# A hybrid attention block on eight cores: the first loads move between two queues, and one VectorE step changes place

## The chip, the cores and the metric

The kernel runs on all 8 cores of one Trainium2 chip. Every core runs the same program on its own 256 rows of the sequence; the cores do not talk to each other. The metric is device time in microseconds (us), that of the slowest core. A core has TensorE (matmuls), VectorE (DVE in the rows), ScalarE (ACT), GpSimd (POOL) and SyncE (SP), each with its own order of instructions, and 16 DMA engines that carry all its transfers. A queue name with a small q (SPq, ACTq) stands for the issuing of transfers.

## The reference

```
h      = RMSNorm_pre(x)                       # x: 2048 x 1024, float32
proj   = h @ W_in                             # q, k, v, z of A and of B, merge gates
y_A    = ChunkedRelBiasAttn(q_A, k_A, v_A) * silu(z_A)        # 8 heads, 9 chunks of 64
y_B    = SlidingWindowGQA_ALiBi_Sinks(q_B, k_B, v_B) * silu(z_B)
m      = sigmoid(g_A) * (y_A @ W_A) + sigmoid(g_B) * (y_B @ W_B)
out    = x + RMSNorm_post(m @ W_out)

# in branch A
dist = arange(CHUNK)[:, None] + A_LEFT_CHUNKS * CHUNK - arange(A_BAND)[None, :]
idx  = clip(dist, -REL_CLIP, REL_CLIP) + REL_CLIP
scores = scores + rel_bias[:, idx]            # rel_bias: 8 heads x 513
```

## The kernel before

A core holds 256 rows of its own and a halo of 512 rows before them, so x comes as a slab of 768 columns, transposed, in eight tiles of 128 x 768 (`xt`, 384 KB each; the first tile also in two halves of 192 KB), and a second time as rows in six tiles (`x_sq`, 512 KB each) for the squares of the norm. The weights come as 58 units of 128 x 1024 (512 KB). To keep float32 accuracy, each weight unit and each x tile is split into a high part, written by ScalarE, and a low part, the rest, written by VectorE; TensorE makes three matmuls of each product: high x high, high x low, low x high.

The order of work is written out by hand for every engine. There are no pools and no planner; semaphores are the only coupling.

The start. GpSimd writes a tile of ones, and TensorE runs 10 warm-up matmuls on it (`keep_busy(WARM)`, L1019). Then come the values of branch A (units 0 to 3), one x tile after the other. For the first x tile, TensorE takes the slab's halves one after the other (L1036, L1039, L1042, three matmuls each, with a filler of two matmuls between the halves). For the tiles 1 to 3, all six row tiles are done with the high parts (L1054), then with the low weights (L1057), then with the low x (L1060). The later tiles go through `three` (L871 to L873). Ahead of the last three row tiles of x's eighth tile, TensorE makes two matmuls with diagonals of the row scales (L1069); VectorE builds those diagonals (L755) from `rstd`, which needs the squares of all six `x_sq` tiles (ScalarE, L345; then L749 on VectorE and a power on GpSimd).

What feeds the start. SyncE issues, in this order: the first half of weight unit 0, the first half of x's first tile, its second half, x's second tile, the rest of unit 0, unit 1 in halves between x's third and fourth tiles, and so on to x's eighth tile, the six `x_sq` tiles, and the units 4 to 57. ScalarE first issues the table of small constants (`small`: the norm's weights and others, 128 rows of 84 bytes) and the relative-position line (`rel_raw`, 8 rows of 513 numbers, 16 KB). Then it splits: `x_high` (L341) waits for `small`, for the first half (`x_first`), then for the second (`x_full[0]`), then for each further tile. VectorE's `x_low` follows each of them.

The relative-position line is read by VectorE alone, in two copies behind its last x tile (L741, L742). They build `rel_row`, which ScalarE stores to HBM, spreads over 128 rows and reads back as the bias much later.

In the attention stage there are eight steps. In step i VectorE runs, among others, `inverse(i)` (L653, L655, L657: the reciprocals of the softmax sums, spread out for a transpose), `p_turned(i)` and the low splits of two weight units (L525). TensorE waits for `inverse(i)` in `turn_rest(i)` before the matmuls of L967. In the last step, i = 7, the split of unit 42 stands ahead of `inverse(7)`; unit 42 is the first of the merge units, which TensorE takes after the last `values_of`.

Of the kernel before, what the change touches and what calls it, by code (L numbers as in the profile page):

```python
# [24 lines left out]
P = 128  # L25
# [10 lines left out]
SLAB = HALO + OWN  # L36
HALF_SLAB = SLAB // 2
# [38 lines left out]
def build_program(nc):  # L76
    def dram(name, shape, kind="ExternalInput"):
        return nc.dram_tensor(name, shape, F32, kind=kind).ap()

    xt_in = dram("xt", (KT, P, SLAB))  # L80
# [4 lines left out]
    rel_in = dram("rel", (NH, REL))  # L85
# [5 lines left out]
    with ExitStack() as ctx:  # L91
        def sb(name, shape, dt=F32):
            at = -(-nc.sbuf_base // 32) * 32
            return ctx.enter_context(nc.sbuf_tensor(name, shape, dt)), at

        def over(name, shape, at, dt=F32):
            return nc.alloc_sbuf_tensor_at(name, shape, dt, offset=at)

        def sem(name):
            return ctx.enter_context(nc.semaphore(name))  # L100
# [9 lines left out]
        xt, xt_at = sb("xt_raw", [P, KT, SLAB])  # L110
# [38 lines left out]
        rel_raw = over("rel_raw", [NH, REL], yT_at)  # L149
# [33 lines left out]
        def as_f32(ap):  # L183
            return ap.bitcast(F32)
# [12 lines left out]
        small_full, rel_full, rel_built, rel_stored, rel_spread, bias_full, bias_ready = \  # L197
            [sem(n) for n in ("small_full", "rel_full", "rel_built", "rel_stored", "rel_spread", "bias_full", "bias_ready")]
        x_full = [sem(f"x_full{k}") for k in range(KT)]
# [30 lines left out]

        BIAS_OPS = len(MOVED) + TH + 2

        block = ctx.enter_context(nc.Block())

        @block.sync
        def _(sp):
            def load_w(u):
                if u >= RAW_SLOTS:

                    sp.wait_ge(lo_ready, u - RAW_SLOTS + 1)  # L240
                sp.dma_start(w_raw[:, u % RAW_SLOTS, :], w_in[u]).then_inc(raw_full[u % RAW_SLOTS], 16)

            def load_x(k):
                sp.dma_start(xt[:, k, :], xt_in[k]).then_inc(x_full[k], 16)


            def halves(region):

                flat = region.rearrange("p n -> (p n)").rearrange("(i p n) -> i p n", i=2, p=P)
                return flat[0], flat[1]  # L250

            w_halves, x_halves = halves(w_in[0]), halves(xt_in[0])
            sp.dma_start(w_raw[:, 0, 0:HALF], w_halves[0]).then_inc(first_full, 16)
            sp.dma_start(xt[:, 0, 0:HALF_SLAB], x_halves[0]).then_inc(x_first, 16)
            sp.dma_start(xt[:, 0, HALF_SLAB:SLAB], x_halves[1]).then_inc(x_full[0], 16)
            load_x(1)
            sp.dma_start(w_raw[:, 0, HALF:UNIT], w_halves[1]).then_inc(raw_full[0], 16)
            w_halves = halves(w_in[1])
            sp.dma_start(w_raw[:, 1, 0:HALF], w_halves[0]).then_inc(second_full, 16)
            load_x(2)  # L260
            sp.dma_start(w_raw[:, 1, HALF:UNIT], w_halves[1]).then_inc(raw_full[1], 16)
            load_x(3)
            load_w(2)
            load_x(4)
            load_x(5)
            load_w(3)
            load_x(6)
            load_x(7)
            for tile in range(TS):
                sp.dma_start(x_sq[:, tile, :], x_in[tile]).then_inc(rows_full[tile], 16)  # L270
            load_w(4)
            load_w(5)

            for u in range(6, U_M):
                load_w(u)

            sp.wait_ge(scores_read, 2 * STEPS)
            sp.dma_start(gpost[:, :], gpost_in).then_inc(tail_full, 16)
            for u in range(U_M, U_O):
                load_w(u)  # L280
            for t in range(TO):
                sp.dma_start(x_rows[:, t, :], x_in[TH + t]).then_inc(tail_full, 16)
            for u in range(U_O, UNITS):
                load_w(u)
            for t in range(TO):
                for n, cols in enumerate(STORES):
                    sp.wait_ge(added, len(STORES) * t + n + 1)
                    sp.dma_start(out[t][:, cols], out_rows[:, t, cols]).then_inc(stored, 16)
            sp.wait_ge(stored, len(STORES) * TO * 16)
# [42 lines left out]
        def _(act):  # L332
# [92 lines left out]
                               accum_out=ssq[:, h, t:t + 1]).then_inc(out_sq, 1)  # L425

            act.dma_start(small[:, :], small_in).then_inc(small_full, 16)
            act.dma_start(rel_raw[:, :], rel_in).then_inc(rel_full, 16)

            act.wait_ge(consts, 2)  # L430
            act.activation(hrstd[:, :], mhalf[:, 0:TO], ACT.Copy)
# [90 lines left out]
        def _(dve):  # L522
            def split_lo(u):
                dve.wait_ge(hi_ready, u)
                dve.tensor_tensor(w_lo[:, u % SLOTS, :], w_raw[:, u % RAW_SLOTS, :], as_f32(w_hi[:, u % SLOTS, :]),  # L525
                                  ALU.subtract).then_inc(lo_ready, 1)
# [112 lines left out]
            def softmax_args_b(s):  # L639
                hp, par = s // TO, s % 2  # L640
                dve.wait_ge(biased_b, 2 * s + 2)
                dve.tensor_reduce(rmax[:, 2:4], pb[:, par, :, :], AX.X, ALU.max).then_inc(max_b, 1)
                dve.wait_ge(max_b, s + 1)
                dve.scalar_tensor_tensor(out=nmax[:, 2:4], in0=rmax[:, 2:4], scalar=-1.0, in1=nsink[:, :, hp],
                                         op0=ALU.mult, op1=ALU.min).then_inc(nmax_b, 1)
                dve.wait_ge(nmax_b, s + 1)
                dve.tensor_tensor(esink[:, :], sink[:, :, hp], nmax[:, 2:4], ALU.add).then_inc(sink_arg, 1)

            def inverse(s):

                par = s % TO
                dve.wait_ge(exp_sink, s + 1)
                dve.tensor_tensor(rsum[:, par, 2:4], rsum[:, par, 2:4], esink[:, :], ALU.add).then_inc(sum_b, 1)  # L653
                dve.wait_ge(sum_b, s + 1)
                dve.reciprocal(rinv[:, :], rsum[:, par, :]).then_inc(inv_raw, 1)  # L655
                dve.wait_ge(inv_raw, s + 1)
                dve.tensor_copy(rinv_wide[:, :, :], rinv[:, :].unsqueeze(2).broadcast_to([P, 4, HD])).then_inc(inv_ready, 1)  # L657
# [7 lines left out]
            def p_turned(s):  # L665
                par = s % 2
                dve.wait_ge(turned_b, s + 1)
                dve.tensor_copy(b_turned(par).rearrange("p j (h n) -> p h j n", h=2),
                                ps[:, 0:4, :].rearrange("p (h b) n -> p h b n", h=2)[:, :, 0, 0:P].rearrange("p h (j n) -> p h j n", j=2))\
                   .then_inc(pt_ready[3], 1)  # L670
                dve.wait_ge(turned_rest, s + 1)
                share_of(s)
                dve.tensor_copy(pa[:, par, :, 4 * P:5 * P],
                                ps[:, BANK_PT[0], 0:2 * P].rearrange("p (j n) -> p j n", j=2)).then_inc(pt_ready[2], 1)

            def y_gated(s):
                dve.wait_ge(share_ready, s + 1)
                dve.wait_ge(pv_done, s + 1)
                dve.tensor_tensor(y[:, :, :], ps[:, BANK_PT[0], Y0:2 * Y0].rearrange("p (b n) -> p b n", b=2),
                                  share[:, :, :], ALU.mult).then_inc(y_ready, 1)  # L680

            def y_low(s):
                hp, t = divmod(s, TO)
                dve.wait_ge(yt_hi, s + 1)
                dve.tensor_tensor(yT_lo[:, hp::HP, t * P:t * P + P], y[:, :, :],
                                  as_f32(yT_hi[:, hp::HP, t * P:t * P + P]), ALU.subtract).then_inc(yt_read, 1)
# [122 lines left out]
            for i in range(1, STEPS):  # L809
                if i < STEPS - 1:  # L810
                    split_lo(U_G + 2 * i + 2)
                y_low(i - 1)
                if i == STEPS - 1:
                    split_lo(U_G + 2 * i + 2)
                inverse(i)
                if i + 1 < STEPS:
                    softmax_args_a(i + 1)
                p_turned(i)
                if i + 1 < STEPS:
                    softmax_args_b(i + 1)  # L820
                split_lo(U_G + 2 * i + 3)
                y_gated(i)
# [427 lines left out]
```

## Time and profile before

| | |
|---|---|
| time, median of 3 runs | 260.25 us (259.38 to 260.48) |
| time of the profiled execution | 260.84 us |
| its span, first to last instruction of the slowest core (7) | 258.9 us |
| spans of the eight cores | 256.1 to 258.9 us |
| busy on core 7: TensorE matmuls, VectorE, ScalarE, GpSimd | 97%, 65%, 52%, 9% |
| moved by DMA on core 7 | 45.42 MB |

The rows further down come from this one execution; times in them are us from the start of that core's span. In a row of a timeline stand start, duration, engine, line, operation, what is written and read, its shape and how many instructions are merged; in square brackets stands the engine's idle time before it and what ended it. Matmuls are pipelined: the duration of one is longer than the distance to the next. L341 is line 341 of the kernel before.

### The profile page before, as it was taken

The page shows a single profiled execution, that of the slowest core. Times are in us where ns is not written, and L with a number is a line of the kernel's source. Part 1 is how long each engine was busy: PE and PEld are TensorE (multiplying, and loading weights), DVE is VectorE, ACT ScalarE, POOL GpSimd, SP SyncE. Part 2 cuts the span into 40 slices and gives each one's busy share as a digit, 9 for nine tenths or more (in the row PEclk, how much of TensorE's full clock was granted, in tenths as well). Part 3 has the DMA queues.
Part 4 walks back from the last instruction along what each step waited for, and adds up shares of the span by engine and source line. Part 5 has one row for each costly group of instructions (what it writes and reads, how often), then busy time and mean ns, then how long its engine had stood idle before and what let it go on. Part 6 is the DMA issues. An engine that isn't in the chain of part 4 may idle for free.

```text
span 258.9 us, 4131 instructions; the slowest of 8 cores (256.1 to 258.9 us)
## 1 busy us (share of the span) xinstructions
PE 250.5 (97%) x1616; PEld 210.5 (81%) x1616; DVE 169.3 (65%) x333; ACT 134.2 (52%) x236; POOL 22.1 (9%) x22
## 2 busy tenths in 40 slices
PE   7999999999999999999999999999999999999990
PEld 6788888988888888888888788788888788787880
DVE  1677052715523888776999977877885646876564
ACT  3474844404321655755568667767765644343531
POOL 2000020000000199600000000000000000000000
PEclk9999999999999999999999999999999999999997
DMA  6999985999949955576521642220007998451004
GB/s 159 291 338 329 350 305 183 163 149 192 276 116 241 344 184 208 162 187 216 163 84 32 213 167 84 81 81 3 0 3 208 310 337 325 141 161 65 4 0 162
DMA packets 13188, 45.42 MB, mean 175 GB/s; under 512 B 1504, under 2 KB 2016, under 8 KB 13040
## 3 DMA queue, kind: packets, MB, share of 16 engines
q1 hardware_dynamic: 11808, 39.33, 46.8%
q10 hardware_dynamic: 1360, 5.82, 10.6%
q8 instruction: 13, 0.21, 0.4%
q14 instruction: 7, 0.06, 0.1%
HBM read 44.07 MB, written 4.22 MB: 186 GB/s over the span
## 4 chain that ended last, share of the span: by engine, by line
PE 88%; DMA 5%; DVE 3%; issue 2%; ACT 1%; SPq 0%; POOLq 0%; POOL 0%; DVEq 0%; ACTq 0%
PE ps L871 16%; PE ps L873 15%; PE ps L872 15%; PE ps L885 13%; PE ps L886 6%; PE ps L937 4%; PE ps L978 3%; DMA w_raw<-w 3%; DMA xt_raw<-xt 2%; PE ps L889 2%; PE ps L1054 2%; PE ps L1060 2%; PE ps L1057 2%; PE ps L947 1%; PE ps L888 1%
## 5 line engine op out<-in xcount | busy, mean ns | idle before, releaser
L525 DVE TENSOR_TENSOR w_lo<-w_raw,w_hi 128x1024 fp32r<-128x1024 f32 x56 | 68.3, 1224 | 20.9 <-ACT w_hi L338 20.6
L338 ACT ACTIVATE w_hi<-w_raw 128x1024 fp32r<-128x1024 f32 x56 | 59.1, 1056 | 36.1 <-PE ps L873 32.5
L885 PE MATMUL ps<-act_parts,w_hi 128*128 128x512 f32 x140 | 50.3, 398 | 0.0
L871 PE MATMUL ps<-w_hi,act_parts 128*128 128x512 f32 x120 | 49.0, 409 | 0.0
L873 PE MATMUL ps<-w_hi,act_parts 128*128 128x512 f32 x120 | 46.9, 391 | 0.0
L872 PE MATMUL ps<-w_lo,act_parts 128*128 128x512 f32 x120 | 46.8, 390 | 0.0
L886 PE MATMUL ps<-act_parts,w_lo 128*128 128x256 f32 x140 | 39.3, 281 | 0.0
L885 PEld LDWEIGHTS ps<-act_parts,w_hi 128*128 128x128 f32 x140 | 26.3, 188 | 5.7
L886 PEld LDWEIGHTS ps<-act_parts,w_lo 128*128 128x128 f32 x140 | 26.4, 189 | 0.8
L871 PEld LDWEIGHTS ps<-w_hi,act_parts 128*128 128x128 f32 x120 | 22.5, 188 | 5.1 <-DVE w_lo L525 0.2
L873 PEld LDWEIGHTS ps<-w_hi,act_parts 128*128 128x128 f32 x120 | 22.5, 188 | 4.9
L872 PEld LDWEIGHTS ps<-w_lo,act_parts 128*128 128x128 f32 x120 | 22.6, 188 | 4.2
L366 ACT ACTIVATE own_lo<-ps 128x256 f32<-128x256 f32 x20 | 7.6, 382 | 33.9 <-PE ps L889 33.9
L871 PE MATMUL ps<-act_parts,w_hi 128*128 128x512 f32 (+1 forms) x48 | 17.5, 365 | 0.0
L873 PE MATMUL ps<-act_parts,w_lo 128*128 128x512 f32 (+1 forms) x48 | 17.4, 363 | 0.0
L872 PE MATMUL ps<-act_parts,w_hi 128*128 128x512 f32 (+1 forms) x48 | 17.4, 363 | 0.0
L567 DVE TENSOR_TENSOR ps<-ps,own_lo 128x256 f32<-128x256 f32 x4 | 1.7, 433 | 21.4 <-ACT own_lo L366 21.4
L329 POOL TENSOR_TENSOR r<-var,mhalf 128x1 f32<-128x1 f32 x2 | 1.1, 561 | 145.5 <-DVE var L851 145.5
L387 ACT ACTIVATE pa<-pa,nmax 128x640 f32<-128x640 f32 x16 | 13.0, 818 | 0.0
L871 PE MATMUL ps<-w_hi,yT_hi 128*128 128x512 f32 x32 | 12.7, 396 | 0.0
L320 POOL TENSOR_SCALAR bias<-bias,small_sb 128x1024 f32<-128x1024 f32 x4 | 12.6, 3168 | 0.1
L873 PE MATMUL ps<-w_hi,yT_lo 128*128 128x512 f32 x32 | 12.5, 390 | 0.0
(144 smaller groups left out, 392.8 us busy)
## 6 DMA issues: line engine op xcount, KB each, us to landing
w_raw<-w SPq DMA_DIRECT2D x56, 512.0 KB, 4.6
x_sq<-x_rows SPq DMA_DIRECT2D x6, 512.0 KB, 16.2
rel_rows<-rel_line ACTq DMA_DIRECT2D x1, 3072.0 KB, 25.6
xt_raw<-xt SPq DMA_DIRECT2D x7, 384.0 KB, 9.5
bias<-rel_rows ACTq DMA_DIRECT2D x1, 2560.0 KB, 14.0
w_raw<-w SPq DMA_DIRECT2D x4, 256.0 KB, 7.3
x_rows<-x_rows SPq DMA_DIRECT2D x2, 512.0 KB, 7.7
out<-out_rows SPq DMA_DIRECT2D x2, 320.0 KB, 2.2
```

The lines of the kernel that those rows point to most:

```text
L320: pool.tensor_scalar(bias[:, :, x * P:x * P + P], bias[:, :, x * P:x * P + P], halo_mask[:, x:x + 1], None, ALU.add).then_inc(bias_ready, 1)
L338: act.activation(w_hi[:, u % SLOTS, :], w_raw[:, u % RAW_SLOTS, :], ACT.Copy).then_inc(hi_ready, 1)
L366: act.activation(own_lo[:, n % 2, :], ps[:, bank, OWN:2 * OWN], ACT.Copy).then_inc(own_out, 1)
L387: act.activation(pa[:, par, j, :], pa[:, par, j, :], ACT.Exp, bias=nmax[:, j:j + 1], accum_out=rsum[:, par, j:j + 1]).then_inc(exp_a, 1)
L525: dve.tensor_tensor(w_lo[:, u % SLOTS, :], w_raw[:, u % RAW_SLOTS, :], as_f32(w_hi[:, u % SLOTS, :]), ALU.subtract).then_inc(lo_ready, 1)
L871: pe.matmul(out_ap, lh, rh, start=start, stop=False)
L872: pe.matmul(out_ap, lh, rl, start=False, stop=False)
L873: return pe.matmul(out_ap, ll, rh, start=False, stop=stop)
L885: pe.matmul(out, wh, both, start=(k == 0), stop=False)
L886: pe.matmul(ps[:, bank, 0:OWN], wl, act_hi[:, k, HALO:SLAB], start=False, stop=False)
L937: mm = pe.matmul(scores[j][:, m0:m0 + n], q[rows], k[rows, c0:c0 + n], start=(i == 0), stop=(i == 2))
L978: pe.matmul(ps[j * HD:j * HD + HD, BANK_PT[0], ya:ya + P], v_a[:, t + x, (2 * hp + j) * HD:(2 * hp + j + 1) * HD], pa[:, s % 2, j, x * P:x ...
```

## The change

Three edits. The load of the relative-position line leaves ScalarE and stands in SyncE's queue behind x's eighth tile. The loads of the second half of x's first tile and of x's second tile leave SyncE and are issued by ScalarE, behind the small table. In the last attention step VectorE runs `inverse(7)` ahead of the low split of unit 42.

```
+        def halves(region):
+            flat = region.rearrange("p n -> (p n)").rearrange("(i p n) -> i p n", i=2, p=P)
+            return flat[0], flat[1]
+
         @block.sync
...
             sp.dma_start(w_raw[:, 0, 0:HALF], w_halves[0]).then_inc(first_full, 16)
             sp.dma_start(xt[:, 0, 0:HALF_SLAB], x_halves[0]).then_inc(x_first, 16)
-            sp.dma_start(xt[:, 0, HALF_SLAB:SLAB], x_halves[1]).then_inc(x_full[0], 16)
-            load_x(1)
             sp.dma_start(w_raw[:, 0, HALF:UNIT], w_halves[1]).then_inc(raw_full[0], 16)
...
             load_x(7)
+            sp.dma_start(rel_raw[:, :], rel_in).then_inc(rel_full, 16)
             for tile in range(TS):
                 sp.dma_start(x_sq[:, tile, :], x_in[tile]).then_inc(rows_full[tile], 16)
...
             act.dma_start(small[:, :], small_in).then_inc(small_full, 16)
-            act.dma_start(rel_raw[:, :], rel_in).then_inc(rel_full, 16)
+            act.dma_start(xt[:, 0, HALF_SLAB:SLAB], halves(xt_in[0])[1]).then_inc(x_full[0], 16)
+            act.dma_start(xt[:, 1, :], xt_in[1]).then_inc(x_full[1], 16)
...
                 y_low(i - 1)
+                inverse(i)
                 if i == STEPS - 1:
                     split_lo(U_G + 2 * i + 2)
-                inverse(i)
```

ScalarE at its start, before and after. `xt_raw` is x's transposed slab, 128x384 a half tile and 128x768 a tile, `act_parts` its split parts.

```order
1 L427 DMA small_sb<-small 128x21
2 L428 DMA rel_raw<-rel 8x513
3 L431 ACT_TABLE_LOAD
4 L431 ACTIVATE hrstd<-mhalf 128x2
5 L341 ACTIVATE act_parts<-xt_raw,small_sb 128x384 x2
6 L341 ACTIVATE act_parts<-xt_raw,small_sb 128x768
```

```order
1 L426 DMA small_sb<-small 128x21
2 L427 DMA xt_raw<-xt 128x384
3 L428 DMA xt_raw<-xt 128x768
4 L431 ACT_TABLE_LOAD
5 L431 ACTIVATE hrstd<-mhalf 128x2
6 L340 ACTIVATE act_parts<-xt_raw,small_sb 128x384 x2
```

The line's issue is gone, and two issues of x stand in its place, ahead of the table load.

SyncE's issues at the start, before and after. `w_raw` is a weight unit, 128x512 a half of one.

```order
1 L253 DMA w_raw<-w 128x512
2 L254 DMA xt_raw<-xt 128x384
3 L255 DMA xt_raw<-xt 128x384
4 L244 DMA xt_raw<-xt 128x768
5 L257 DMA w_raw<-w 128x512
6 L259 DMA w_raw<-w 128x512
7 L244 DMA xt_raw<-xt 128x768
```

```order
1 L253 DMA w_raw<-w 128x512
2 L254 DMA xt_raw<-xt 128x384
3 L255 DMA w_raw<-w 128x512
4 L257 DMA w_raw<-w 128x512
5 L249 DMA xt_raw<-xt 128x768
...
11 L249 DMA xt_raw<-xt 128x768 x2
12 L267 DMA rel_raw<-rel 8x513
13 L269 DMA x_sq<-x_rows 128x1024 x6
```

The half tile at place 2 keeps its place; all that stood behind x's second tile comes two places earlier, and the line stands between x's last tiles and `x_sq`.

VectorE in the last attention step, the difference.

```order
-L525 TENSOR_TENSOR w_lo<-w_raw,w_hi 128x1024
-L653 TENSOR_TENSOR rsum<-rsum,esink 128x2
-L655 RECIPROCAL rinv<-rsum 128x4
-L657 COPY rinv_wide<-rinv 128x256
+L653 TENSOR_TENSOR rsum<-rsum,esink 128x2
+L655 RECIPROCAL rinv<-rsum 128x4
+L657 COPY rinv_wide<-rinv 128x256
+L525 TENSOR_TENSOR w_lo<-w_raw,w_hi 128x1024
```

The three instructions of `inverse(7)` pass one split. TensorE's and GpSimd's orders stay as they are.

## Rows read from the trace of the kernel before

**Rows 1.** The cores: span of each and mean granted TensorE clock.

```profile
core 0: 257.5 us, clock 0.995
...
core 2: 256.4 us, clock 0.993
...
core 5: 256.1 us, clock 0.997
...
core 7: 258.9 us, clock 0.994
```

**Rows 2.** The chain that ended last, core 7, 0 to 14 us: start, us, what.

```profile
1.16 4.70 DMA xt_raw<-xt
...
5.95 0.62 ACT act_parts L341
...
6.71 1.62 PE ps L1036 x3
```

**Rows 3.** The timeline of core 7, 0 to 16 us.

```profile
0.99 4.64 PE L1019 MATMUL ps<-ones 128*128 128x128 f32 x20 [0.99 <-POOL mhalf L294]
...
13.01 1.53 PE L1054 MATMUL ps<-w_hi,act_parts 128*128 128x512 f32 x6
```

**Rows 4.** The timeline of core 5, 0 to 16 us.

```profile
4.61 0.62 ACT L341 ACTIVATE act_parts<-xt_raw,small_sb 128x384 fp32r<-128x384 f32 x1 [1.23 <-DMA xt_raw<-xt]
...
5.37 1.03 PE L1036 MATMUL ps<-w_hi,act_parts 128*128 128x512 f32 x3
...
8.38 0.94 ACT L341 ACTIVATE act_parts<-xt_raw,small_sb 128x768 fp32r<-128x768 f32 x1 [1.53 <-DMA xt_raw<-xt]
...
10.11 1.52 PE L1054 MATMUL ps<-w_hi,act_parts 128*128 128x512 f32 x6
```

**Rows 5.** The timeline of core 2, 0 to 16 us.

```profile
5.44 1.62 PE L1036 MATMUL ps<-w_hi,act_parts 128*128 128x512 f32 x3
...
10.91 1.52 PE L1054 MATMUL ps<-w_hi,act_parts 128*128 128x512 f32 x6
```

**Rows 6.** The timeline of core 0, 0 to 16 us.

```profile
6.52 1.12 ACT L341 ACTIVATE act_parts<-xt_raw,small_sb 128x384 fp32r<-128x384 f32 x2 [3.23 <-DMA xt_raw<-xt]
...
7.28 0.93 PE L1036 MATMUL ps<-w_hi,act_parts 128*128 128x512 f32 x3 [1.65 <-ACT act_parts L341]
...
11.96 1.53 PE L1054 MATMUL ps<-w_hi,act_parts 128*128 128x512 f32 x6
```

**Rows 7.** DMA queues, core 0, 3 to 4 us: packets, MB, share of 16 engines.

```profile
q10 hardware_dynamic: 104, 0.02, 43.9%
```

**Rows 8.** DMA queues, core 4, 3 to 4 us; q1 is SyncE's, q10 ScalarE's.

```profile
DMA packets 366, 0.37 MB, mean 368 GB/s; under 512 B 145, under 2 KB 326, under 8 KB 366
...
q1 hardware_dynamic: 244, 0.34, 92.1%
q10 hardware_dynamic: 122, 0.02, 12.5%
```

**Rows 9.** DMA queues, core 4, 4 to 5 us.

```profile
q1 hardware_dynamic: 97, 0.15, 109.6%
```

**Rows 10.** Stretches of core 7: busy us of PE, PEld, DVE, ACT, POOL, PEclk, DMA share, GB/s.

```profile
1.00:4.00 3.00, 3.00 (x14) 3.00 (x15) 0.26 (x1) 1.49 (x2) 0.83 (x3) 1.00 0.71 179
4.00:7.00 3.00, 1.92 (x9) 1.66 (x9) 1.18 (x3) 1.05 (x2) 0.00 (x0) 1.00 0.83 208
```

**Rows 11.** The timeline of core 7, 20 to 35 us.

```profile
22.45 0.94 ACT L341 ACTIVATE act_parts<-xt_raw,small_sb 128x768 fp32r<-128x768 f32 x1 [1.00 <-DMA xt_raw<-xt]
...
33.45 0.17 DVE L749 TENSOR_SCALAR var<-ssx 128x6 f32<-128x6 f32 x1 [7.67 <-ACT x_sq L345]
```

**Rows 12.** The timeline of core 5, VectorE, 23 to 62 us.

```profile
35.35 1.26 DVE L755 TENSOR_SCALAR diag<-ident,rstd 128x128 f32<-128x128 f32 x6
```

**Rows 13.** The chain of core 5, 36 to 40 us: start, us, what.

```profile
36.79 1.43 PE ps L1069 x4
```

**Rows 14.** The timeline of core 7, 194 to 208 us.

```profile
202.15 1.23 DVE L525 TENSOR_TENSOR w_lo<-w_raw,w_hi 128x1024 fp32r<-128x1024 f32 x1 [2.48 <-ACT w_hi L338]
...
204.04 0.44 PE L967 MATMUL ps<-ident,rinv_wide 128*128 128x128 f32 x2 [0.28 <-DVE rinv_wide L657]
```

More of the change, by code:

```diff
@@ L231, in build_program, with halves @@
         BIAS_OPS = len(MOVED) + TH + 2
+        def halves(region):
+            flat = region.rearrange("p n -> (p n)").rearrange("(i p n) -> i p n", i=2, p=P)
+            return flat[0], flat[1]
         block = ctx.enter_context(nc.Block())
@@ L244, in load_x @@
                 sp.dma_start(xt[:, k, :], xt_in[k]).then_inc(x_full[k], 16)
-            def halves(region):
-                flat = region.rearrange("p n -> (p n)").rearrange("(i p n) -> i p n", i=2, p=P)
-                return flat[0], flat[1]
             w_halves, x_halves = halves(w_in[0]), halves(xt_in[0])
@@ L254, in _ @@
             sp.dma_start(xt[:, 0, 0:HALF_SLAB], x_halves[0]).then_inc(x_first, 16)
-            sp.dma_start(xt[:, 0, HALF_SLAB:SLAB], x_halves[1]).then_inc(x_full[0], 16)
-            load_x(1)
             sp.dma_start(w_raw[:, 0, HALF:UNIT], w_halves[1]).then_inc(raw_full[0], 16)
@@ L268, in _ @@
             load_x(7)
+            sp.dma_start(rel_raw[:, :], rel_in).then_inc(rel_full, 16)
             for tile in range(TS):
@@ L427, in _ @@
             act.dma_start(small[:, :], small_in).then_inc(small_full, 16)
-            act.dma_start(rel_raw[:, :], rel_in).then_inc(rel_full, 16)
+            act.dma_start(xt[:, 0, HALF_SLAB:SLAB], halves(xt_in[0])[1]).then_inc(x_full[0], 16)
+            act.dma_start(xt[:, 1, :], xt_in[1]).then_inc(x_full[1], 16)
             act.wait_ge(consts, 2)
@@ L812, in _ @@
                 y_low(i - 1)
+                inverse(i)
                 if i == STEPS - 1:
                     split_lo(U_G + 2 * i + 2)
-                inverse(i)
                 if i + 1 < STEPS:
```

## The prediction, made before the changed kernel was run

> **What bounds the kernel now.** Read the cores first: the time is that of the slowest of eight, and their spans run from 256.1 us (core 5) to 258.9 us (core 7), though all run one program [rows 1]. So the question is what differs between cores. The chain of waits of core 7 begins with the load of the first half of x's first tile, 1.16 + 4.70 us; then comes one ScalarE split of 0.62 us, and from 6.71 us on only matmuls follow each other [rows 2]. Next comes the timeline of that place on four cores. I call the start of ScalarE's first L341 the **mark**: that half tile has just landed. Core 5 has its mark at 4.61, core 7 at 5.95, core 0 at 6.52 us [rows 2, 4, 6]. From the mark to TensorE's first L1036 it is 0.76 us on all three (5.37 - 4.61, 6.71 - 5.95, 7.28 - 6.52). From there to the first L1054, the matmuls of x's second tile, it is 4.68 us on core 0 and 4.74 on core 5, but 5.47 on core 2 and 6.30 on core 7 [rows 3 to 6]. From L1054 to the end of the span it is 245.5 (core 0), 245.5 (core 2), 246.0 (core 5) and 245.9 us (core 7) [rows 1, 3 to 6]. All that differs is thus over by 13 us: **span = mark + 0.76 + 4.7 + 245.7 = mark + 251.2, plus a clock loss** of 0.8 on core 2 and 1.6 on core 7. It gives 257.7 for core 0 (its row: 257.5) and 255.8 for core 5 (256.1).
>
> The loss is one of TensorE's clock. On cores 2 and 7 the first three L1036 took 1.62 us, on core 0 0.93 [rows 2, 5, 6]: a pitch of 0.54 us against about half of it, so the lower of the two levels (1.2 instead of 2.4 GHz), though the column of the granted clock reads 1.00 [rows 10]. The warm-up matmuls end at 5.63 us [rows 3]; core 7 then sat idle for 1.1 us, core 2 not at all, and core 0 idled 1.65 us without a loss. Idling does not decide it alone, but the larger loss of the two stands behind the longer idle time.
>
> **Why the mark is late on some cores.** In the transfers of 3 to 4 us, ScalarE's queue (q10: the table of small constants and the relative-position line, 16 KB in 8 rows) took 43.9% of the 16 engines' time on core 0 and 12.5% on core 4, for the same 0.02 MB [rows 7, 8]. The difference is 31% of 16 us, 5 us of engine time. The small table's 128 rows are in both, so I put it down to the line, whose 8 rows sit on 8 engines at most. ScalarE waits for the whole count of 16, so one engine that is held for 1 to 2 us delays the mark by as much: core 0's is 1.9 us behind core 5's, core 7's 1.3.
>
> **The line leaves the start.** It goes behind x's eighth tile in SyncE's queue. Without it the late marks of 5.95 and 6.52 would fall to core 5's 4.6. Its only reader is VectorE's L741, the copy right behind the work on x's eighth tile. That tile has landed on core 7 at 22.45, so the line lands between 22.5 and 24.5 (two us more if it is held as on core 0). VectorE's short work there is followed by an idle time of 7.67 us until L749, from 25.8 to 33.45 [rows 11]. The move costs nothing under that cover; without the cover each us late would be one on the line's way to the bias.
>
> **The line's new neighbours.** Behind it stand the six tiles of x_sq, whose squares feed rstd and the diagonals (L755), which TensorE wants at L1069. On core 5 the diagonals end at 35.35 + 1.26 = 36.61, and L1069 begins at 36.79 [rows 12, 13]. With a mark of 5.3 TensorE asks 0.7 later, at 37.5. So 0.9 us of delay on x_sq cost nothing there, and more costs in full. I take 0; the other bound, a hold of 2 us, gives 1.1. It cannot be below nothing, since the load only adds to what is ahead of x_sq.
>
> **Two loads change queue.** The second half of x's first tile (192 KB) and x's second tile (384 KB) leave SyncE. The loads behind them are issued two places earlier, and no matmul waited for one of them [rows 2]: 0. On ScalarE two issues replace the line's one ahead of the table load; ScalarE then waits for the mark anyway: 0. What costs is bandwidth. So far the 192 KB stood behind the half tile that sets the mark; now they run beside it. If the engines serve the two queues in turn, the half tile waits for up to 192 KB of the other: 0.5 us at core 4's 0.37 MB/us, 0.9 at core 7's 208 GB/s [rows 8, 10]. If SyncE's lead of one place holds, it is 0, and it cannot be less. Both queues have packets in the same us in rows 8, which speaks for serving in turn, so I take 0.65: mark 4.65 + 0.65 = 5.3 on every core.
>
> The Trainium skill (DMA: Bandwidth & Descriptors, Queues, rings and completion order) has this in a stronger form: each engine goes round the queues packet by packet, and a completion lands only behind all earlier writes of that engine, those of other queues too. By that rule the sum would take 0.9, and 259.5 us come out; core 0's row agrees with it in that a hold in ScalarE's queue shows in a mark of SyncE's.
>
> The second half is wanted only behind nine matmuls and the filler, and x's second tile (split on core 5 from 8.38 to 9.3) at 10.11 [rows 4]: 0.8 us of cover, with the load issued earlier than now: 0.
>
> **VectorE's last step.** inverse(7) moves ahead of the split of unit 42. On core 7 this split ran from 202.15 to 203.38 with the inverse behind it, and TensorE waited 0.28 us for it at L967 [rows 14]. Ahead of the split VectorE had been idle for 2.48 us, room for the inverse's three short instructions. So -0.28 on core 7, and 0 on a core whose split was not late. The split itself comes up to 0.6 us later where VectorE was busy; TensorE wants its unit only in the merge, after the last values_of: 0.
>
> **Sum.** Worst core: 5.3 + 251.2 = 256.5. For the clock I add core 2's 0.8: with a mark of 5.3 TensorE idles from 5.63 to 6.06, 0.4 us, nearer to core 2's none than to core 7's 1.1; the ends are 0 and 1.6. That is a span of 257.3. The profiled execution took 260.84 us at a span of 258.9, 1.94 around it: 257.3 + 1.94 = **259.2 us**, 1.6 less than that execution. It had core 7's bad case, though, and the median of the runs is 260.25: between medians I expect 1.05 us, 0.4%.
>
> **Rivals.** *Clean* (18%): SyncE's half tile keeps its lead and nothing holds an engine. All marks are 4.7, and the worst core is as core 2 now, 256.4: 258.3 us. For it: cores 2 and 5, with early marks, end within 0.3 us of each other [rows 1]. Against: 576 KB now start beside the half tile.
>
> *Another packet takes the line's place* (20%): long packets are not the line's own. On core 4, where the line was quick, SyncE's 97 packets of 4 to 5 us took 109.6% of 16 us, 0.18 us each, against 0.06 for the 244 of the us before [rows 8, 9]. If one strikes the second half while it runs beside the first, some core's mark stays near 6.2: 6.2 + 251.2 + 0.8 + 1.94 = 260.1, no change. The Trainium skill (same page, Issuing engines are not separate DMA queues) says that a second issuing engine saves only the time of issue; by that rule nothing is won by the new queue, and no row here shows it to be otherwise.
>
> *Slower* (8%): the half tile waits for all 576 KB. With its own and the first weights' 448 KB that is 1.05 MB; core 7 moved 0.54 MB in 1 to 4 us and 208 GB/s after it [rows 10], so 1.05 MB are through at 6.5. Core 5's mark came 1.05 us behind core 7's first 0.46 MB (3.56), so the mark is 7.5. TensorE idles for 2.6 us, and core 7's 1.6 comes on top: 7.5 + 251.2 + 1.6 + 1.94 = 262.2. It turns slower than now beyond a worst mark of about 6.5.
>
> *The line holds x_sq* (6%): the 1.1 us above on the worst core: 259.2 + 1.1 = 260.3, no change.
>
> **How the numbers follow.** The forecast has 48%, its own range 258.6 to 259.8 (mark 5.2 to 5.5, loss 0.3 to 1.1). A measurement of this kernel can tell 0.5% from no change, so faster means below 258.95: all of the clean case and 20 of the forecast's 48, 38%. Slower is the 8% case; the rest, 54%, is within. The range takes in the clean case, the forecast and both cases of no change, 258.1 to 261.0, and leaves out the slower case.
>
> **What would show it.** In the changed profile: the marks of all cores near 5.3 and within 0.6 us of each other (clean: 4.7; slower: beyond 6.5); from L1054 to the end still 245.4 to 246.0; no idle time before L1069, none at L967; L741 ahead of L749's wait. Wrong it would be if the marks spread as widely as now, if x's second tile held L1054, or if the diagonals held L1069.

## The result, and the profile of the changed kernel

The changed kernel takes **261.92 us** (median of 6 runs, 261.06 to 263.11); the kernel before, run beside it, 260.11 us (6 runs, 259.38 to 261.02). The ratio is 1.007, with a 95% interval of 1.0042 to 1.0098: 1.81 us slower, where the forecast expected to win 1.05. In the last of the three batches of experiments below, cores 0 to 3 ran at a lower granted clock in every execution of every kernel, the kernel before included, so there only cores 4 to 7 are compared; in the other batches disturbed executions are left out, and of the profile of the step alone, disturbed on cores 2 to 5, the other four cores are read.

The profiled execution took 262.15 us, 1.85 around a span of 260.3 us. The cores view of it, which answers to [rows 1]:

```profile
core 0: 259.3 us, clock 0.990
...
core 2: 256.3 us, clock 0.996
core 3: 260.3 us, clock 0.998
...
core 5: 256.3 us, clock 0.997
core 6: 256.1 us, clock 0.996
core 7: 258.7 us, clock 0.994
```

Cores 2, 5 and 6 end where the best cores of the kernel before ended; cores 0, 3 and 7 do not. The chain that ended last, on core 3 (start, us, what), has the shape of [rows 2] and the mark later. The table gives the mark (start of the first split, now L340) and what follows on each core, read from the timelines and the cores view. The third column is the start of the first L1036, the fourth the passage from there to the first L1054, the fifth the rest of the span.

```profile
1.18 5.22 DMA xt_raw<-xt
...
6.48 0.62 ACT act_parts L340
...
7.24 1.62 PE ps L1036 x3
```

| core | mark | L1036 | L1036 to L1054 | L1054 to end |
|---|---|---|---|---|
| 0 | 6.60 | 7.36 | 6.28 | 245.7 |
| 1 | 5.64 | 6.40 | 4.68 | 245.5 |
| 2 | 5.19 | 5.95 | 4.68 | 245.7 |
| 3 | 6.48 | 7.24 | 7.51 | 245.6 |
| 4 | 6.44 | 7.20 | 4.62 | 245.4 |
| 5 | 5.04 | 5.80 | 4.90 | 245.6 |
| 6 | 5.22 | 5.98 | 4.63 | 245.5 |
| 7 | 6.49 | 7.25 | 5.97 | 245.5 |

So two things were lost, both before 15 us. **The mark**: three cores lie at 5.04 to 5.22, as forecast, one at 5.64, and four at 6.44 to 6.60. **The passage to L1054**: 4.6 to 4.9 us on five cores, but 5.97, 6.28 and 7.51 on three of the four late ones. The timelines of core 5 and of core 3 show both (columns as in rows 3):

```profile
5.04 1.12 ACT L340 ACTIVATE act_parts<-xt_raw,small_sb 128x384 fp32r<-128x384 f32 x2 [1.41 <-DMA xt_raw<-xt]
...
5.80 0.94 PE L1036 MATMUL ps<-w_hi,act_parts 128*128 128x512 f32 x3 [0.18 <-ACT act_parts L340]
```

```profile
0.99 4.64 PE L1019 MATMUL ps<-ones 128*128 128x128 f32 x20 [0.99 <-POOL mhalf L293]
...
7.24 1.62 PE L1036 MATMUL ps<-w_hi,act_parts 128*128 128x512 f32 x3 [1.61 <-ACT act_parts L340]
...
11.92 1.62 PE L1036 MATMUL ps<-w_hi,act_parts 128*128 128x512 f32 x3
13.35 0.88 PE L1039 MATMUL ps<-w_lo,act_parts 128*128 128x512 f32 x3
...
14.75 1.52 PE L1054 MATMUL ps<-w_hi,act_parts 128*128 128x512 f32 x6
```

On core 3 the 20 matmuls of the warm-up (two for each of its ten products) take 4.64 us, TensorE idles 1.61 us, and then three L1036 take 1.62 us, at 7.24 and again at 11.92; only at 13.35 do three matmuls take 0.88. On core 5 (idle 0.18 us) three L1036 take 0.94. I call 0.94 us for three full pitch, and 1.62 half pitch. Core 0 idles longest, 1.93 us, and there the column PEclk of the stretches (the third figure from the end, in parts of full speed) shows the clock going down and coming back:

```profile
8.00:9.00 1.00, 1.00 (x5) 0.80 (x4) 0.79 (x2) 0.18 (x1) 0.00 (x0) 0.76 1.05 340
9.00:10.00 1.00, 1.00 (x4) 0.73 (x3) 0.86 (x2) 0.42 (x1) 0.00 (x0) 0.50 0.96 292
10.00:11.00 1.00, 1.00 (x6) 0.91 (x5) 0.45 (x1) 1.00 (x2) 0.00 (x0) 0.50 1.08 277
11.00:12.00 1.00, 1.00 (x4) 0.87 (x4) 1.00 (x2) 0.07 (x1) 0.00 (x0) 0.53 0.86 288
12.00:13.00 1.00, 1.00 (x6) 0.81 (x5) 0.17 (x1) 0.88 (x2) 0.00 (x0) 1.00 1.02 356
```

TensorE is busy in all five of these stretches, and from the second to the fourth at half speed (1.2 GHz): the wait had ended at 7.36, and the loss comes after it.

What runs beside the half tile shows in the transfers of 3 to 4 and of 4 to 5 us (queue: packets, MB, share of 16 engines; q1 is SyncE's, q10 ScalarE's). First core 3 (mark 6.48), then core 6 (mark 5.22), both stretches of each:

```profile
q1 hardware_dynamic: 164, 0.24, 73.0%
q10 hardware_dynamic: 135, 0.08, 61.0%
...
q1 hardware_dynamic: 25, 0.04, 51.9%
q10 hardware_dynamic: 49, 0.06, 42.0%
```

```profile
q1 hardware_dynamic: 143, 0.20, 70.8%
q10 hardware_dynamic: 139, 0.12, 34.2%
...
q1 hardware_dynamic: 43, 0.06, 98.7%
```

From 3 to 4 us ScalarE's queue used 9.8 us of engine time on core 3 (61.0% of 16 us) for 0.08 MB, but 5.5 on core 6 for 0.12 MB: 0.072 and 0.039 us a packet. In the next us core 3's engines moved 74 packets in all, SyncE's at 0.33 us each (51.9% of 16 us over 25). What was ScalarE's 0.02 MB in [rows 7, 8] is now 0.08 to 0.12 MB on these two cores, beside the half tile that sets the mark. These means do not tell a late core from an early one, though: from 4 to 5 us SyncE's packets were longer still on core 6 (98.7% of 16 us over 43, 0.37 us each), and the four late cores had moved less of ScalarE's queue from 3 to 4 us (0.02 to 0.08 MB) than the four others (0.11 to 0.14). Which packet makes a core late is not shown.

The two other edits did what the forecast said. VectorE on core 3 (the line is read at 24.79, ahead of the long wait), the chain of core 3 at L1069, which only matmuls precede, and L967 on core 7, without the wait of [rows 14]; on no core did L1069 or L967 wait:

```profile
24.79 0.34 DVE L741 COPY rel_row<-rel_raw 8x383 f32<-8x383 f32 x1
...
33.65 0.17 DVE L749 TENSOR_SCALAR var<-ssx 128x6 f32<-128x6 f32 x1 [7.51 <-ACT x_sq L344]
```

```profile
41.20 0.23 PE ps L873
41.43 0.65 PE ps L1069 x2
```

```profile
203.79 0.38 PE L967 MATMUL ps<-ident,rinv_wide 128*128 128x128 f32 x2
```

### The profile page after: what moved, and what is told of

The parts are those of the page before. It is cut to its first block, busy times and chain, and to the rows that moved or that the text cites. A ratio compares the mean times of both kernels' runs of the same rounds, so it can differ in the third digit from the quotient of the medians.

```text
span 260.3 us, 4131 instructions; the slowest of 8 cores (256.1 to 260.3 us)
## 1 busy us (share of the span) xinstructions
PE 251.6 (97%) x1616; PEld 211.5 (81%) x1616; DVE 171.7 (66%) x333; ACT 134.5 (52%) x236; POOL 23.5 (9%) x22
## 4 chain that ended last, share of the span: by engine, by line
PE 93%; DMA 2%; issue 2%; DVE 1%; ACT 1%; POOLq 0%; POOL 0%; DVEq 0%; SPq 0%; ACTq 0%
PE ps L871 18%; PE ps L873 17%; PE ps L872 16%; PE ps L885 13%; PE ps L886 6%; PE ps L937 4%; PE ps L978 4%; DMA xt_raw<-xt 2%; PE ps L889 2%; PE ps L947 2%; PE ps L1060 2%; PE ps L1057 2%; PE ps L1054 2%; PE ps L1036 1%; PE ps L888 1%
## 5 line engine op out<-in xcount | busy, mean ns | idle before, releaser
L525 DVE TENSOR_TENSOR w_lo<-w_raw,w_hi 128x1024 fp32r<-128x1024 f32 x56 | 69.5, 1245 | 20.8 <-ACT w_hi L337 20.7
L319 POOL TENSOR_SCALAR bias<-bias,small_sb 128x1024 f32<-128x1024 f32 x4 | 13.7, 3436 | 0.1
L873 PE MATMUL ps<-w_hi,yT_lo 128*128 128x512 f32 x32 | 12.5, 390 | 0.0
```

The costliest lines, as they stand in the source:

```text
L319: pool.tensor_scalar(bias[:, :, x * P:x * P + P], bias[:, :, x * P:x * P + P], halo_mask[:, x:x + 1], None, ALU.add).then_inc(bias_ready, 1)
L873: return pe.matmul(out_ap, ll, rh, start=False, stop=stop)
```

## The experiments

Two theories went into the runs. A: the loads on ScalarE's queue run beside the half tile and make the mark late, and TensorE's clock, after the idle time, costs more than the lateness. B: something else of the change costs it (the line in front of x_sq, the moved step, the order behind the half tile), or lateness alone. Ratios are to the kernel before on the same chip. Batch one: 258.83 us for the kernel before (13 runs); batch two: 259.02 (9 runs).

### The line alone

The kernel before, with the relative-position line behind x's eighth tile:

```diff
             load_x(7)
+            sp.dma_start(rel_raw[:, :], rel_in).then_inc(rel_full, 16)
...
-            act.dma_start(rel_raw[:, :], rel_in).then_inc(rel_full, 16)
```

> The kernel before with one edit: the relative-position line is loaded in SyncE's queue behind x's eighth tile; x's loads stay on SyncE. Theory A (the line's hold was real, and what makes the changed kernel slower is that 576 KB now run beside the half tile): marks (start of the first split of x) of 4.6 to 4.9 us on every core, hardly any idle time of TensorE behind the warm-up, 258.0 to 258.8 us, 0.5 to 0.8% faster than before. Theory B (some packet is always slow at 3.5 to 5 us, and the line was only the one that was struck): marks up to 6 to 6.5 on a few cores as before, 260.0 +- 0.4.

Measured: 258.57 us (4 runs), ratio 1.000 (0.996 to 1.004). The marks are 4.60 to 5.34 on all eight cores, the spans 255.5 to 256.3. Core 1:

```profile
4.60 0.61 ACT L342 ACTIVATE act_parts<-xt_raw,small_sb 128x384 fp32r<-128x384 f32 x1 [1.93 <-DMA xt_raw<-xt]
...
5.36 0.93 PE L1036 MATMUL ps<-w_hi,act_parts 128*128 128x512 f32 x3 [0.26 <-ACT act_parts L342]
```

What follows: the marks of this execution are what the forecast's clean case wanted, and its time is that case's (258.15 against 258.3). Yet against the kernel before nothing is gained that can be measured, since that itself runs at 258.83 here; theory A's 0.5 to 0.8% did not come. Rare late cores are in both: one of the 4 executions has a core with a span of 258.3 us, as 2 of the 13 of the kernel before have (258.2 and 258.3). The line in front of x_sq costs nothing that shows.

### The two queues alone

The changed kernel with the line back on ScalarE's queue, ahead of the two x loads, and the step in its old place:

```diff
             act.dma_start(small[:, :], small_in).then_inc(small_full, 16)
+            act.dma_start(rel_raw[:, :], rel_in).then_inc(rel_full, 16)
             act.dma_start(xt[:, 0, HALF_SLAB:SLAB], halves(xt_in[0])[1]).then_inc(x_full[0], 16)
             act.dma_start(xt[:, 1, :], xt_in[1]).then_inc(x_full[1], 16)
...
-            sp.dma_start(rel_raw[:, :], rel_in).then_inc(rel_full, 16)
```

> The kernel before with one edit: the second half of x's first tile and x's second tile are issued by ScalarE behind the small table and the line; the line stays on ScalarE at the start. Theory A: the two loads beside the half tile carry the whole loss, so as slow as the changed kernel or a little more, 261.5 to 262.8 us, marks of 6.4 to 6.8 on several cores. Theory C (the line behind x's eighth tile or the moved step carries the loss): as before, 260.1.

Measured: 260.14 us, ratio 1.0048 (1.0018 to 1.0078). The loss is there, smaller than the 261.5 to 262.8 expected, and in another place. Core 0:

```profile
4.56 0.62 ACT L339 ACTIVATE act_parts<-xt_raw,small_sb 128x384 fp32r<-128x384 f32 x1 [0.41 <-DMA xt_raw<-xt]
...
8.91 0.61 ACT L339 ACTIVATE act_parts<-xt_raw,small_sb 128x384 fp32r<-128x384 f32 x1 [3.73 <-DMA xt_raw<-xt]
...
9.58 0.98 PE L1036 MATMUL ps<-w_hi,act_parts 128*128 128x512 f32 x3 [0.74 <-ACT act_parts L339]
...
12.29 1.62 PE L1054 MATMUL ps<-w_hi,act_parts 128*128 128x512 f32 x6 [0.35 <-ACT act_parts L339]
```

The marks are early (4.51 to 4.78, one core 5.48), not the 6.4 to 6.8 of theory A. From 3 to 4 us ScalarE's queue moved only 0.01 MB here:

```profile
q1 hardware_dynamic: 239, 0.37, 100.7%
q10 hardware_dynamic: 77, 0.01, 7.6%
```

SyncE's queue behind the half tile is in the changed order in this kernel too, so that order is not what makes marks late. The x loads stand behind the line here and hardly run beside the half tile. But the second half, which has left SyncE's queue, is now split only at 8.91 on core 0, and TensorE waits 0.74 us for it and 0.35 more for x's second tile at L1054. Seven of the eight cores wait for one of the two, 0.22 to 1.27 us at a time; core 0 loses 1.2 us more to the lower clock, since its first L1036 are at half pitch. The second queue costs in both places of the line, ahead of the mark or behind it.

### The step alone

```diff
+                inverse(i)
                 if i == STEPS - 1:
                     split_lo(U_G + 2 * i + 2)
-                inverse(i)
```

> The kernel before with one edit: in the last attention step VectorE runs the inverse ahead of the split of unit 42. Theory A: no difference in the time, 260.1 +- 0.4, and no idle time of TensorE at L967. Theory C: 0.5 us or more slower, with a new wait in the merge.

Measured: 258.74 us (8 runs), ratio 1.0004 (0.9965 to 1.0044): no difference. A gain of 0.28 us on one core is below what this comparison can tell. This kernel has the line in its old place on ScalarE's queue, and its marks are as early as with the line moved: 4.43 to 5.02 on cores 0, 1, 6 and 7. The latest, core 7:

```profile
5.02 0.61 ACT L341 ACTIVATE act_parts<-xt_raw,small_sb 128x384 fp32r<-128x384 f32 x1 [1.65 <-DMA xt_raw<-xt]
```

### The changed kernel with a longer warm-up

```diff
-WARM, FILL = 10, 2
+WARM, FILL = 13, 2
```

> The changed kernel with 13 warm-up matmuls in place of 10, so that TensorE is busy up to about 7.0 us and not 5.6. Theory K (most of the loss is TensorE's clock, which stays at or falls to its lower level behind the idle time of 1.6 to 1.9 us): first matmuls at full pitch on nearly all cores, worst span about 258.4, 260.2 to 260.6 us, faster than the changed kernel by some 1.5 us though the early cores start up to 1 us later. Theory A without K (the late marks alone cost): the worst cores gain nothing, 262.0.

Measured: 259.28 us, ratio 1.0019 (0.9999 to 1.004); spans 255.4 to 257.1. The marks are as late as in the changed kernel on four cores (6.05 to 6.29), but every L1036 is at full pitch. The warm-up ends between 5.55 and 6.53 us, not at the 7.0 expected. Core 1:

```profile
0.99 4.65 PE L1019 MATMUL ps<-ones 128*128 128x128 f32 x26 [0.99 <-POOL mhalf L293]
...
6.05 1.22 ACT L340 ACTIVATE act_parts<-xt_raw,small_sb 128x384 fp32r<-128x384 f32 x2 [2.41 <-DMA xt_raw<-xt]
...
6.81 0.94 PE L1036 MATMUL ps<-w_hi,act_parts 128*128 128x512 f32 x3 [1.17 <-ACT act_parts L340]
...
11.50 1.53 PE L1054 MATMUL ps<-w_hi,act_parts 128*128 128x512 f32 x6
```

From L1036 to L1054 it is 4.69 us, though the mark is late and TensorE idled 1.17 us: theory K's sign, which theory A without K does not give. Against batch one's kernel before, the loss is 0.45 us, which the interval does not tell from nothing; the changed kernel with ten loses 1.81 (the result above) and 2.32 (next), each against the kernel before beside it.

### The changed kernel again, and its loads one at a time

Batch two had the changed kernel itself, and two kernels that give ScalarE's queue one of the two loads (the other goes back to SyncE, behind the half tile; line and step as in the changed kernel). Second half only:

```diff
             sp.dma_start(xt[:, 0, 0:HALF_SLAB], x_halves[0]).then_inc(x_first, 16)
+            load_x(1)
...
-            act.dma_start(xt[:, 1, :], xt_in[1]).then_inc(x_full[1], 16)
```

Second tile only:

```diff
             sp.dma_start(xt[:, 0, 0:HALF_SLAB], x_halves[0]).then_inc(x_first, 16)
+            sp.dma_start(xt[:, 0, HALF_SLAB:SLAB], x_halves[1]).then_inc(x_full[0], 16)
...
-            act.dma_start(xt[:, 0, HALF_SLAB:SLAB], halves(xt_in[0])[1]).then_inc(x_full[0], 16)
```

> The changed kernel unaltered, on the chip on which the parts are compared. Theory A (both loads beside the half tile delay it, and TensorE's clock adds to it): marks 5.0 to 5.3 us on the undisturbed cores and about 6.5 on the others, 1.3 to 2.5 us above the kernel before. Were the loss one of the first chip alone, it would be equal to the kernel before within 0.4 us.

> The changed kernel with x's second tile back in SyncE's queue behind the half tile; only the second half of x's first tile (192 KB) is issued by ScalarE. Theory A1 (the second half is what runs beside the first): marks as in the changed kernel, 5.0 to 6.6 us, time within 0.5 us of the changed kernel. Theory A2 (x's second tile does it): marks 4.6 to 4.9 and the time of the kernel before.

> The changed kernel with the second half of x's first tile back in SyncE's queue behind the first half; only x's second tile (384 KB) is issued by ScalarE, right behind the small table. Theory A1: its packets too run beside the half tile and are twice as long (3 KB), so marks of 5.2 to 6.6 us and 1 to 2.5 us above the kernel before. Theory A2': only what is wanted late has moved, marks 4.6 to 4.9, time as before.

| kernel | median, us | ratio (95%) | marks |
|---|---|---|---|
| changed, again | 261.34 | 1.0097 (1.004 to 1.0154) | 4.56 to 6.58, four over 6 |
| second half only | 261.00 | 1.0077 (1.0045 to 1.0109) | 4.93 to 6.42, four over 6 |
| second tile only | 262.42 | 1.0137 (1.0071 to 1.0202) | 5.63 to 7.08, seven over 6 |

Either load alone costs about what both do, as theories A1 expected, so what matters is a load beside the half tile and not which. The larger one costs more by its median (6 runs against 12 and 11; the intervals overlap), and its median core is at 258.4 us, where the other two have 256.9. The changed kernel's slowest core here is core 4, whose clock falls while it works, as core 0's did above; with the second tile alone it is core 2. A row of each (first core 4 of the changed kernel again, two stretches, then core 2 with the second tile only, its timeline):

```profile
7.00:8.00 1.00, 0.66 (x3) 0.54 (x4) 0.68 (x2) 0.70 (x2) 0.00 (x0) 0.88 0.96 310
8.00:9.00 1.00, 1.00 (x4) 0.81 (x3) 0.70 (x2) 0.00 (x0) 0.00 (x0) 0.50 1.02 363
```

```profile
7.32 1.62 PE L1036 MATMUL ps<-w_hi,act_parts 128*128 128x512 f32 x3 [1.70 <-ACT act_parts L341]
...
14.75 1.52 PE L1054 MATMUL ps<-w_hi,act_parts 128*128 128x512 f32 x6
```

### The loads written behind ScalarE's first copy

```diff
             act.dma_start(small[:, :], small_in).then_inc(small_full, 16)
-            act.dma_start(xt[:, 0, HALF_SLAB:SLAB], halves(xt_in[0])[1]).then_inc(x_full[0], 16)
-            act.dma_start(xt[:, 1, :], xt_in[1]).then_inc(x_full[1], 16)
...
             act.activation(hrstd[:, :], mhalf[:, 0:TO], ACT.Copy)
+            act.dma_start(xt[:, 0, HALF_SLAB:SLAB], halves(xt_in[0])[1]).then_inc(x_full[0], 16)
+            act.dma_start(xt[:, 1, :], xt_in[1]).then_inc(x_full[1], 16)
```

> The changed kernel with ScalarE's two loads issued behind its table load and its first copy, at about 3.3 us and not at 1.2. Theory A: the half tile is alone again, marks 4.6 to 4.8 us on all cores; but the second half then lands at 7.5 to 9 us and is wanted at 7.9, so TensorE waits there for 0.5 to 1.5 us: 0.5 to 1.5 us above the kernel before, less than the changed kernel. Theory Q (the queue, not the time of issue, is what hurts): marks as in the changed kernel.

Measured: 260.89 us, ratio 1.0066 (1.0033 to 1.0098), marks 4.66 to 6.60. Theory A's early marks did not come, and the timeline of core 1 says why:

```profile
1.18 1.28 ACT L429 ACT_TABLE_LOAD   x1 [1.18 <-PEq L1246]
1.25 0.37 ACTq L430 DMA_DIRECT2D xt_raw<-xt  x1
1.65 0.45 ACTq L431 DMA_DIRECT2D xt_raw<-xt  x1
2.48 0.20 ACT L429 ACTIVATE hrstd<-mhalf 128x2 f32<-128x2 f32 x1
```

The loads stand behind the copy in the program, yet are issued at 1.25 and 1.65 us, while the table load still runs and 0.8 us ahead of that copy (changed kernel: 1.18 and 1.66). The edit delayed nothing, so the run is a third measurement of the changed kernel and tells nothing between the theories.

### Warm-up lengths, read on cores 4 to 7

Four kernels, all with one number changed where WARM is set: 13 in the first three, 7 in the last. The second also has the relative-position line moved, as in the first experiment; the third is the changed kernel, the others are made from the kernel before.

```diff
-WARM, FILL = 10, 2
+WARM, FILL = 13, 2
```

> The kernel before with thirteen warm-up products in place of ten, nothing else. Theory A (a late first half costs little by itself, and TensorE's clock after the idle behind the warm-up costs the rest): the warm-up ends near 6 us on a core whose mark (start of ScalarE's first split) is late, all L1036 products run at full pitch, spans at most 257.5, and the median lies 0 to 1 us under the kernel before, since there only some cores of some executions lose to the clock. Theory B (the loss is only the lateness of the loads): no difference, ratio 0.998 to 1.002, and cores with a late mark end as late as before.

> The kernel before with the relative-position line moved behind x's eighth tile and thirteen warm-up products: the version that the experiments so far favour, as nothing but the small vectors stands on ScalarE's queue early. Theory A: marks 4.6 to 5.0 on nearly all cores, no loss of clock, spans 255.4 to 256.5, median 0.5 to 1.5 us under the kernel before. Theory B (the line's place does not matter and the warm-up neither): ratio 0.998 to 1.002.

> The changed kernel with thirteen warm-up products, once more, now beside the kernel before with thirteen: what the two x loads on ScalarE's queue cost where the clock no longer falls. Theory A: late marks (over 6.0) on some cores again, all products at full pitch, median 0.8 to 1.6 us above g1, about the lateness of the worst core. Theory B (two queues lose nothing once the clock is held): equal to g1 within 0.3 us.

> The kernel before with seven warm-up products in place of ten: the idle behind the warm-up is made longer (it ends near 4.2 us) with the loads left where they are. Theory A: the idle ahead of the first L1036 is 1.1 us or more on every core, TensorE's pitch in L1036 is lower on several cores, the passage from L1036 to L1054 grows from 4.68 us to 5.5 or more on those, median 0.8 to 3 us above the kernel before, as much as the changed kernel loses, with no load moved. Theory B (the loads' lateness makes the loss): marks as before, no difference, ratio 0.998 to 1.002.

The slowest of cores 4 to 7, median over the executions (spans in us):

| kernel | executions | slowest of cores 4 to 7 |
|---|---|---|
| before | 11 | 258.4 |
| before, 13 | 11 | 258.9 |
| before with the line moved, 13 | 8 | 258.8 |
| changed, 13 | 8 | 259.5 |
| before, 7 | 8 | 260.3 |

From L1054 to the end it is 247.5 to 248.1 us on these cores for all four kernels, 2 us longer than in the other batches but the same in all, so here too the differences arise before. With seven products and no load moved the kernel before loses 1.9 us. Core 4 of that kernel has an early mark, and yet:

```profile
0.99 3.36 PE L1019 MATMUL ps<-ones 128*128 128x128 f32 x14 [0.99 <-POOL mhalf L294]
...
4.59 1.12 ACT L341 ACTIVATE act_parts<-xt_raw,small_sb 128x384 fp32r<-128x384 f32 x2 [1.31 <-DMA xt_raw<-xt]
...
5.35 1.62 PE L1036 MATMUL ps<-w_hi,act_parts 128*128 128x512 f32 x3 [1.00 <-ACT act_parts L341]
...
10.04 1.03 PE L1036 MATMUL ps<-w_hi,act_parts 128*128 128x512 f32 x3
```

From 5.35 to the first L1054 at 12.29 it is 6.94 us, 2.3 more than the 4.68 at full pitch, behind an idle time of 1.00 us. The 14 matmuls of this warm-up take 0.24 us each, as long as those of core 3 above (0.23): the clock had not risen in it. That is the clock's price with nothing late. It strikes two of the four cores; the two others idle 1.23 and 1.38 us and lose nothing. Theory A's gain for thirteen products in the kernel before did not come: it loses 0.5 us. Core 7 of that kernel (before, 13) shows what the longer warm-up costs a core with an early mark, whose L1036 now begins 1.70 behind the mark and not 0.76:

```profile
4.71 0.61 ACT L341 ACTIVATE act_parts<-xt_raw,small_sb 128x384 fp32r<-128x384 f32 x1 [1.33 <-DMA xt_raw<-xt]
...
6.41 0.95 PE L1036 MATMUL ps<-w_hi,act_parts 128*128 128x512 f32 x3
```

With thirteen in both, the changed kernel stays 0.6 us behind (259.5 against 258.9; 259.3 to 260.2 over its executions against 258.4 to 259.4), a little less than the 0.8 to 1.6 expected: the price of the late marks without the clock, on the slowest of four cores. The version that the runs seemed to favour, line moved and thirteen products, does not beat the kernel before on these cores (258.8 against 258.4).

## Why the prediction was wrong

**What bounds the kernel, and the formula: held.** From mark to first L1036 it is 0.76 us on all cores, from L1054 to the end 245.4 to 245.7. (The pitch of 0.54 us that it reads is a duration divided by three; from start to start it is 1.42 us for three on core 3, from 7.24 to 8.66, and 0.77 on core 0. That it is about half the speed stands.) Span = mark + 251.2 + clock loss gives 6.48 + 251.2 + (7.51 - 4.68) = 260.5 for core 3 (its row: 260.3) and 6.60 + 251.2 + (6.28 - 4.68) = 259.4 for core 0 (259.3).

**The line leaves the start: not shown.** In the profiled execution of the kernel before, the four cores with late marks (5.56 to 6.52) are those on which ScalarE's queue took 25.5 to 43.9% from 3 to 4 us; on the others it took 9.7 to 12.5%. That fits the forecast's reading. But with the line in its old place the marks of later profiles are early too: 4.43 to 5.02 (step alone, four cores), 4.66 to 4.92 (before, 13, cores 4 to 7) and 4.59 to 4.97 (before, 7, cores 4 to 7), against 4.60 to 5.34 with the line moved. So the line at the start does not make late marks in every execution, and no run shows that its move takes them away; how much of the 1.3 to 1.9 us it is worth stays open. Nor was there much to win: in batches one and two the kernel before was at 258.83 and 259.02 us, over 1 us below the 260.11 of the result, and of the 176 spans of single cores in them none was above 258.6, where the profiled execution had 258.9.

**"So I take 0.65: mark 4.65 + 0.65 = 5.3 on every core": the first step that failed.** For cores 2, 5 and 6 it is right within 0.3 (5.04 to 5.22). The marks as a whole spread from 5.04 to 6.60, nearly as widely as before (4.61 to 6.52), which the forecast had named as a sign of being wrong. "On every core" is what was wrong. The rival *another packet takes the line's place* described what happened (a mark "near 6.2"; it was 6.44 to 6.60). It was given 20%, with [rows 8, 9] already showing packets of 0.18 us from 4 us on. That the loads beside the half tile push its last packets into that stretch is my reading of it; no run isolates it. With eight cores in the race, one is nearly always struck: all 17 executions of the changed kernel have a core with a span of 258.4 us or more, 2 of the 22 of the kernel before in batches one and two do. The Trainium skill (DMA: Bandwidth & Descriptors, Issuing engines are not separate DMA queues) says that a second issuing engine saves only the time to initiate the transfer; the runs agree in that nothing was won, and add a price: in the kernels with x loads beside the half tile and ten warm-up products it was 0.7 to 1.4%. The same page (Queues, rings and completion order) has each engine go round the queues packet by packet; the trace agrees in that both queues moved data in the same us (0.08 to 0.12 MB of ScalarE's from 3 to 4 us beside SyncE's 0.20 to 0.24), and does not show the order of the packets. The mark that the forecast drew from this rule, 5.55, is 0.9 to 1.05 short of the four late ones.

**"For the clock I add core 2's 0.8": the second, and the larger.** The clock loss of the worst core was 2.8 us, beyond the upper end of 1.6. The step read the loss as a matter of 0.4 us of idle time, since it had the mark at 5.3; at 6.5 TensorE idles 1.6 to 1.9 us. Two terms that were summed as if independent hang together: a late mark is an idle time, and in it the clock either fails to rise or falls afterwards. On core 3, the worst, it did not fall: by the pitch it had not risen by the end of the warm-up, and it rose only near 13.3 us. On core 0 it had risen and fell later. The rival with the right mark kept the 0.8 too. With core 3's mark and 2.8 it would have said 6.48 + 251.2 + 2.8 + 1.94 = 262.4, and 262.15 was measured. Where the loss is split by the runs: with the clock held, the loss is 0.45 us (batch one) and 0.6 (cores 4 to 7, both with thirteen products); with the clock as it is, 1.8 to 2.3. So some three quarters of the loss is clock, an estimate, since it compares batches run on different chips. The spans of single cores say the same. In batch two the median core of the changed kernel is 0.7 us behind that of the kernel before (256.9 against 256.2), but 15 of its 88 spans exceed 259.0, where none of 72 does before; with thirteen products, in batch one, none of 80 does.

**Neighbours of the line, the cover for x's second tile, the last step: held.** L741 is ahead of L749's wait, no wait stands ahead of L1069, and L1054 did not wait for x's second tile on any core (in the changed kernel again it did on one, for 0.16 us). The moved step showed no difference that can be measured.

**Slower, 8%: wrong mechanism, about the right time.** It wanted the half tile behind all 576 KB and a mark of 7.5; the worst was 6.60. Its price for the clock, 1.6, was still below the 2.8 found. That its 262.2 is near the measured time is luck: two errors cancel. Its last sentence, that the time turns worse beyond a mark of about 6.5, held.

## What to carry to other kernels

A load that nothing needs yet isn't free on a second queue if a transfer with a waiting engine is still under way: keep the first-needed transfer alone on all queues, and let what comes next stand behind it in its own queue. Where eight cores run and the slowest counts, ask how often the worst case strikes one of eight, not what the typical core does. And price a late start of TensorE together with the idle time that it makes, since the half-speed stretch behind that idle time cost more here than the lateness. A longer warm-up held the clock, but it is not free: thirteen products cost the kernel before 0.5 us.

## What the runs showed of the chip that was not expected

- TensorE's idle time at the start and the clock's loss do not go by one number: 1.00 us (before, seven products, core 4) was followed by 1.62 us for three L1036 and 2.3 us of loss, 1.17 us (changed, thirteen, core 1) by none. How the warm-up went matters beside it. In the profiles with ten products, the two queues alone left out, the cores fall in two groups. Where the warm-up ended at 5.62 or 5.63 us, all its 20 matmuls had taken 0.23 us each, so the clock had not risen in it; these cores lost between nothing and 2.8 us, in no order of their idle time, and both losses of 2.8 are among them. Where the warm-up ended earlier, the clock had risen in it; those that then idled up to 1.76 us lost at most 0.33, and the nine that idled 1.87 us or more lost 1.55 to 1.60 each. On core 0 of the changed kernel, one of the nine (1.93 us), the clock falls only between 8 and 9 us, when TensorE is at work again since 7.36. With thirteen products (batch one) the warm-up ended by 6.53 us on all cores, where 26 matmuls of 0.23 us would have ended at 7.0: the clock had risen everywhere. What decides within the first group is left open.
- The granted clock's column reads 1.00 on core 3 in every stretch from 1 to 15 us, while three L1036 take 1.62 us at 7.24 and at 11.92, as on core 7 in [rows 2, 10]. The pitch of equal matmuls is the surer sign in these first microseconds.
- ScalarE issues a transfer that stands behind a table load and a copy in its program before either has ended (1.25 us against 2.48). Program order alone did not hold the load back; a wait in front of it was not tried.
- On nearly every core of every profile the mean packet of 4 to 5 us is longer than that of 3 to 4 us (0.18 us in [rows 9], 0.33 for SyncE's on core 3 of the changed kernel), on cores with early marks too. What makes them so was not tried.
